# Seven tiles of an MLP's first stage multiplied in F32 without parts, with loads and casts of the late stage moved

**Profiler page.** One profiled execution on the slowest core, in us unless ns is written; L12 is line 12 of the kernel. 1 busy time (PEld: TensorE's weight loads), 2 busy tenths in 40 slices (PEclk: granted clock), 3 DMA queues, 4 the chain that ended last, 5 costly groups with the idle time before them and its releaser, 6 DMA issues.

```text
span 808.7 us, 16840 instructions
## 1 busy us (share of the span) xinstructions
PE 752.4 (93%) x6123; PEld 630.4 (78%) x6123; DVE 568.1 (70%) x1188; ACT 456.4 (56%) x978; POOL 129.5 (16%) x145
## 2 busy tenths in 40 slices
PE   5997999999999998999999889999989999999994
PEld 4862577745776653459998789999989999999993
DVE  4638999999574436865789988888875444966444
ACT  4547655511286565767548787767775344843440
POOL 0797453300000001000000112212100000001000
PEclk9999999999999999999999999999999999999998
DMA  8455429999829999744056679998744555557551
GB/s 325 144 167 161 137 105 350 390 394 374 295 62 357 318 328 389 242 138 160 14 180 206 163 186 228 250 214 234 181 154 135 181 172 170 177 171 224 171 167 56
DMA packets 79021, 171.28 MB, mean 212 GB/s; under 512 B 10019, under 2 KB 15652, under 8 KB 78564
## 3 DMA queue, kind: packets, MB, share of 16 engines
q1 hardware_dynamic: 69092, 141.35, 52.2%
q0 software_dynamic: 7264, 18.37, 9.8%
q10 hardware_dynamic: 2592, 10.59, 3.8%
HBM read 165.60 MB, written 4.67 MB: 211 GB/s over the span
## 4 chain that ended last, share of the span: by engine, by line
PE 65%; DVE 10%; DMA 10%; POOL 7%; ACT 5%; issue 3%; SPq 1%; DVEq 0%; ACTq 0%; POOLq 0%
PE bank L2344 21%; PE bank L2354 12%; PE bank L1904 6%; PE bank L2144 5%; PE bank L2325 5%; POOL regX L641 4%; DMA A_raw<-in_w_mlp 4%; PE bank L2014 4%; PE bank L2120 3%; PE bank L2049 3%; DMA w_raw<-in_w_mlp 2%; DVE h_rest L1759 1%; DMA regX<-in_cv 1%; DMA regQ<-in_ck 1%; PE bank L2242 1%
## 5 line engine op out<-in xcount | busy, mean ns | idle before, releaser
L2344 PE MATMUL bank<-h_rest,w_hi 128*128 128x272 f32 x512 | 148.2, 290 | 0.0
L1763 DVE TENSOR_TENSOR w_lo<-w_raw,w_hi 128x1024 fp32r<-128x1024 f32 x64 | 78.1, 1226 | 73.9 <-ACT w_hi L1095 73.9
L1095 ACT CAST w_hi<-w_raw 128x1024 fp32r<-128x1024 f32 x64 | 66.8, 1049 | 76.2 <-DMA w_raw<-in_w_mlp 76.2
L2344 PEld LDWEIGHTS bank<-h_rest,w_hi 128*128 128x128 f32 x512 | 97.2, 190 | 0.0
L2344 PE MATMUL bank<-hn_hi,w_hi 128*128 128x272 f32 x256 | 74.9, 293 | 2.5 <-DVE w_lo L1763 2.5
L2344 PE MATMUL bank<-hn_hi,w_lo 128*128 128x272 f32 x256 | 74.5, 291 | 0.0
L2344 PE MATMUL bank<-hn_lo,w_hi 128*128 128x272 f32 x256 | 73.8, 288 | 0.7 <-DVE w_lo L1763 0.7
L2344 PE MATMUL bank<-hn_lo,w_lo 128*128 128x272 f32 x256 | 73.6, 288 | 0.0
L1904 PE MATMUL bank<-regR,wring 128*128 128x272 f32 x256 | 62.6, 398 | 0.0
L1904 PEld LDWEIGHTS bank<-regR,wring 128*128 128x128 f32 x256 | 47.5, 190 | 11.4 <-issue 2.4
L2344 PEld LDWEIGHTS bank<-hn_hi,w_hi 128*128 128x128 f32 x256 | 49.1, 192 | 3.1 <-DVE w_lo L1763 2.9
(11 more groups left out here) (332 smaller groups left out, 2083.7 us busy)
## 6 DMA issues: line engine op xcount, KB each, us to landing
w_raw<-in_w_mlp SPq DMA_DIRECT2D x80, 512.0 KB, 3.6
arena<-in_ck SPq DMA_DIRECT2D x96, 256.0 KB, 4.7
arena<-in_cv SPq DMA_DIRECT2D x96, 256.0 KB, 4.3
S_raw<-in_w_mlp SPq DMA_DIRECT2D x64, 256.0 KB, 4.2
regQ<-in_ck SPq DMA_DIRECT2D x32, 256.0 KB
regX<-in_cv SPq DMA_DIRECT2D x32, 256.0 KB, 4.0
S_raw<-in_w_mlp POOLq DMA_DIRECT2D x32, 256.0 KB, 5.4
wring<-in_w_in ACTq DMA_DIRECT2D x12, 512.0 KB, 5.3
```

What stands on the lines that cost most here:

```text
L1095: nc.scalar.copy(w_hi[i % 4][:, :], w_raw[i % 4][:, :]).then_inc(w_hi_rd, 1)
L1763: vec.tensor_tensor(w_lo[i % 4][:, :], w_raw[i % 4][:, :], w_hi[i % 4][:, :].bitcast(F32), ALU.subtract).then_inc(w_lo_rd, 1)
L2344: ins = pe.matmul(out, lhs[s][:, k * P:(k + 1) * P], rhs(k), start=(first and k == 0 and i == 0), stop=(last and k == KT - 1 and i == 2))
```

**Starting point.**

| | before |
|---|---|
| time, median of 3 | 809.71 us (808.61 to 809.95) |
| the profiled execution, its own time | 810.54 us |
| its span in the trace | 808.7 us |
| TensorE matmul busy | 752.4 us (93%) |
| VectorE busy | 568.1 us (70%) |
| ScalarE busy | 456.4 us (56%) |
| granted TensorE clock, mean | 0.989 of full speed |

**Reference program.**

```python
x = x + _rmsnorm(mix, g_post_mix)
f = jnp.square(jax.nn.relu(_rmsnorm(x, g_pre_ffn) @ w_ff1)) @ w_ff2
x = x + _rmsnorm(f, g_post_ffn)
```

**Change tried.** Tiles 3 to 9 of the first stage are multiplied in F32 from the loaded weights and the normalized input, 8 matmuls for a tile in place of 24; their casts on ScalarE and subtractions on VectorE are left out. Since the input is still read in F32, the sums T1 and T4 are written to places of their own, not over it. In the late stage, A22 signals on the semaphores of slots 2 and 3 and no longer on those of S4, its first two blocks are loaded later, S4 is loaded before S2, and S2 of the last tile has a third place. ScalarE casts S1 right behind S2, and S3 ahead of the C12 hidden tile; VectorE makes the low part of S3 behind the U1 sum. The first piece of the second matrix, into slot 0, is loaded after M5 of tile 14 and no longer after M6 of tile 15, and its two parts are made ahead.

```diff
+WHOLE = range(3, 10)
+def split_tiles(j):
+    return sum(i not in WHOLE for i in range(j + 1))
 def split_block(name, n):
-    return HT + 5 * n + LATE.index(name) + 1
+    return split_tiles(HT - 1) + 5 * n + LATE.index(name) + 1
...
-        a11_at = [("wring", 3 * PIECE), ("scp", 0)]
+        a11_at = [("wring", 3 * PIECE), ("scp", 0), ("wgate", BLOCK)]
...
         def place(name, n):
+            if name == "S2":
+                return 2 if n == HT - 1 else n % 2
...
+        t1 = h22[:, KT + KH:HT, :]
+        t4 = h12[:, 0:KH, :]
...
             def load(name, n):
-                block, landed = {"S2": ("A11", a11_in), "S4": ("A12", late_in), "A22": ("A22", late_in), "S1": ("A22", s1_base), "S3": ("A11", s3_base)}[name]
+                block, landed = {"S2": ("A11", a11_in), "S4": ("A12", late_in), "A22": ("A22", piece_in[2:]), "S1": ("A22", s1_base), "S3": ("A11", s3_base)}[name]
...
-                    for name in ("S1", "S3", "S2", "S4", "A22"):
+                    for name in ("S1", "S3", "S2", "S4"):
                         load(name, 0)
...
             eng.wait_ge(prod_mm, done("M2", 14))
-            load("A22", 1)
+            load("A22", 0)
...
-            for j in range(HT):
+            for j in range(HT - 2):
                 eng.wait_ge(prod_mm, done("M6", j))
+                if j == 0:
+                    load("A22", 1)
                 if j + 2 < HT:
+                    load("S4", j + 2)
+                    if j + 2 == HT - 1:
+                        eng.wait_ge(prod_mm, done("M5", j))
                     load("S2", j + 2)
-                    load("S4", j + 2)
...
+            eng.wait_ge(prod_mm, done("M5", HT - 2))
             piece(0, FT)
+            eng.wait_ge(prod_mm, done("M6", HT - 1))
             piece(1, FT + 1)
...
             def round_block(name, n):
                 if name == "S3":
                     eng.wait_ge(s3_in[n % 2], 16 * (n // 2 + 1))
+                elif name == "A22":
+                    eng.wait_ge(piece_in[2 + n % 2], 16 * (HT // 4 + n // 2 + 1))
...
                 keep_m1(j)
-                if j + AHEAD < HT:
+                if j + AHEAD < HT and j + AHEAD not in WHOLE:
                     round_piece(j + AHEAD)
...
                 round_block("A22", j)
+                if n == HT:
+                    round_last_piece(0)
                 if j >= 1:
                     late_hidden("C21", j - 1)
                 if n < HT:
                     round_block("S2", n)
+                    round_block("S1", n)
                 if j + 2 < HT:
                     negate(j + 2)
                 if j >= 1:
                     late_hidden("C22", j - 1)
                 if n < HT:
-                    round_block("S1", n)
+                    round_block("S3", n)
+                else:
+                    round_last_piece(1)
                 if j >= 1:
                     late_hidden("C12", j - 1)
                 if n < HT:
-                    round_block("S3", n)
                     round_block("S4", n)
-                else:
-                    round_last_piece(0)
-                    round_last_piece(1)
...
-                vec.tensor_tensor(b11, b12, b11, ALU.subtract).then_inc(t_rd, 1)
+                vec.tensor_tensor(t1[:, k, :], b12, b11, ALU.subtract).then_inc(t_rd, 1)
...
-                vec.tensor_tensor(b21, b21, t2[:, k, :], ALU.subtract).then_inc(t_rd, 1)
+                vec.tensor_tensor(t4[:, k, :], b21, t2[:, k, :], ALU.subtract).then_inc(t_rd, 1)
...
             def s4(n):
-                eng.wait_ge(late_in[n % 2], 32 * (n // 2 + 1))
+                eng.wait_ge(late_in[n % 2], 16 * (n // 2 + 1))
...
-                if j + AHEAD < HT:
+                if j + AHEAD < HT and j + AHEAD not in WHOLE:
                     rest_of_piece(j + AHEAD)
...
                 if n < HT:
                     rest_of_block("S2", n)
                     rest_of_block("S1", n)
-                    rest_of_block("S3", n)
+                else:
+                    rest_of_last_piece(0)
                 add("U1", j)
                 if n < HT:
+                    rest_of_block("S3", n)
                     rest_of_block("S4", n)
...
+                    if j in WHOLE:
+                        eng.wait_ge(piece_in[s], 16 * (j // 4 + 1))
+                    else:
+                        eng.wait_ge(w_lo_rd, split_tiles(j))
...
+                if j in WHOLE:
+                    for k in range(KH):
+                        at = slice(BLOCK * second + k * P, BLOCK * second + (k + 1) * P)
+                        ins = pe.matmul(bank[2 * (j % 3) + second][:, 0:HALF], w_raw[s][:, at], hn_f32[0][:, KH * second + k, :],
+                                        start=(k == 0), stop=(k == KH - 1))
+                    ins.then_inc(prod_mm, 1)
+                    return
```

More of the change, by code:

```diff
@@ L119 @@
 HIDDEN = 4 * HT
-SPLIT = 6 * HT
+SPLIT = 5 * HT + split_tiles(HT - 1)
 SCP_AT = {1: 0, 2: 256, 3: 640}
@@ L486, in value_f32 @@
         def value_f32(name, k):
-            first, second = hn_f32
-            return {"T1": first[:, k, :], "T2": t2[:, k, :], "T3": second[:, k, :], "B22": second[:, KH + k, :], "T4": first[:, KH + k, :]}[name]
+            second = hn_f32[1]
+            return {"T1": t1[:, k, :], "T2": t2[:, k, :], "T3": second[:, k, :], "B22": second[:, KH + k, :], "T4": t4[:, k, :]}[name]
         block = ctx.enter_context(nc.Block())
@@ L1090, in round_last_piece @@
             def round_last_piece(i):
-                eng.wait_ge(piece_in[i % 4], 16 * (4 + i // 4 + 1))
+                eng.wait_ge(piece_in[i % 4], 16 * ((HT // 4 if i % 4 < 2 else HT // 4 + HT // 2) + i // 4 + 1))
                 if i >= 4:
@@ L1627, in rest_of_piece @@
             def rest_of_piece(n):
-                eng.wait_ge(w_hi_rd, n + 1)
+                eng.wait_ge(w_hi_rd, split_tiles(n))
                 vec.tensor_tensor(w_lo[n % 4][:, :], w_raw[n % 4][:, :], w_hi[n % 4][:, :].bitcast(F32), ALU.subtract).then_inc(w_lo_rd, 1)
@@ L1640, in values @@
                 eng.wait_ge(hn_f, KT + 2 * k + 2)
-                vec.tensor_tensor(b11, b12, b11, ALU.subtract).then_inc(t_rd, 1)
+                vec.tensor_tensor(t1[:, k, :], b12, b11, ALU.subtract).then_inc(t_rd, 1)
                 eng.wait_ge(t_rd, 4 * k + 1)
-                vec.tensor_tensor(t2[:, k, :], b22, b11, ALU.subtract).then_inc(t_rd, 1)
+                vec.tensor_tensor(t2[:, k, :], b22, t1[:, k, :], ALU.subtract).then_inc(t_rd, 1)
                 vec.tensor_tensor(b12, b12, b22, ALU.subtract).then_inc(t_rd, 1)
                 eng.wait_ge(t_rd, 4 * k + 2)
-                vec.tensor_tensor(b21, b21, t2[:, k, :], ALU.subtract).then_inc(t_rd, 1)
+                vec.tensor_tensor(t4[:, k, :], b21, t2[:, k, :], ALU.subtract).then_inc(t_rd, 1)
             def rest_of_values(name, first=0, last=KH):
@@ L1851, in _ @@
                 if n == HT:
-                    rest_of_last_piece(0)
                     rest_of_last_piece(1)
@@ L2364, in first_product @@
                 else:
-                    eng.wait_ge(w_lo_rd, j + 1)
+                    if j in WHOLE:
+                        eng.wait_ge(piece_in[s], 16 * (j // 4 + 1))
+                    else:
+                        eng.wait_ge(w_lo_rd, split_tiles(j))
                     if j >= 3:
                         eng.wait_ge(m1_rd, j - 2)
+                if j in WHOLE:
[5 more added lines that the diff above has]
+                    return
                 product(2 * (j % 3) + second, w_hi[s][:, cols], w_lo[s][:, cols], lambda k: hn_hi[:, KH * second + k, c],
```

**Predicted.** The prediction took TensorE as nearly full and waiting for VectorE in the stretch the change touches. It summed +1.2 - 2.9 - 1.4 = -3.1 us to 806.5 us, range 803.2 to 809.8, with chance 0.70 of faster.

**After the run.** Faster: a run takes 0.54% less time than it did.

The changed kernel takes 805.68 us (median of 7, 805.28 to 806.36); the kernel before, run beside it, 809.95 us. The ratio is 0.9946, interval 0.9926 to 0.9966, so the change is worth 4.4 us, between 2.8 and 6.0. The profiled execution has a span of 803.4 us, against 808.7 before.

What follows compares the result with a forecast made beforehand.

Steps and rivals of the forecast that it cites:

- +1.2 in the first stage: First stage: F32 tiles cost TensorE 4.9 us over seven tiles, of which about 1.2 us shows at the stage's end.
- -2.9 in the late one: Late stage: S4 no longer waits for the next A22 block, so 2.9 of the 3.6 us of waits go.
- -1.4 in the last: Last stage: slot 0 is loaded sooner and ScalarE stands less, so 1.4 of the 2.3 us of waits go.
- VectorE's own work alone sets tile 13 from there: First stage: after the reciprocal at 441.04, VectorE's own work, left unchanged, sets tile 13 at 459.30.
- TensorE pays 0.7 us a tile: First stage: 8 F32 matmuls take 3.72 us against 3.02 for 24 in parts, 0.70 us more per tile.
- the 8 us freed on VectorE buy nothing: First stage: VectorE's 8 us of saved subtractions lie ahead of the work that sets tile 13 and buy nothing.
- the path that the forecast named: First stage: M2 of tile 6 ends 1.2 us later and starts piece 10's load, whose rounding stands ahead of the root.
- the mechanism named: Last stage: with slot 0 loaded sooner, slot 1's piece has the queue alone and ScalarE stands less, 1.4 us.
- The way to be wrong that was named: Late stage: A22, loaded later, becomes the wait; VectorE's order still stalls TensorE; about 812 us, chance of slower 0.13.

**Why the prediction was right, and where its terms were off.**

The prediction said 806.5 us, 3.1 us below the kernel before, as +1.2 in the first stage, -2.9 in the late one and -1.4 in the last. The measured time is 805.68, 4.4 below (2.8 to 6.0). The direction, the range and where the gain comes from held. Two of the three terms were too small, in opposite directions: the late stage gained 2.7 us more than forecast, the first lost 2.1 more, so that the total came as near as it did in part by luck. (The sum gives 806.6 us from the 809.7 before; the 806.5 is 0.1 off.)

**The cause of the gain is the late stage.** In the profiled execution it went from 126.63 to 121.07 us. Two things together did that, shown by runs of their own: A22 on semaphores of its own, so that VectorE's subtraction for S4 does not wait for a block that is needed only a tile later (alone 2.6 us faster, 1.1 to 4.1); and with it S1's cast right behind S2's and S3's cast and subtraction moved (together 5.0 us faster, 3.1 to 6.9, late stage 121.26 us). The order alone gave no clear gain (1.3 us, with an interval that holds zero), and TensorE's waits for A22's low part were still 3.9 us. In the kernel before, VectorE stood 8.8 us of the late stage at S4's subtraction for the load of A22; with the semaphores that row is gone.

**The late term was mis-sized: 2.9 forecast, 5.6 measured.** The step that failed was to take a stall's cost from the row of idle time, 3.6 us, and to give the changed order nothing. With the semaphores alone the row fell by just the 2.9 us of the forecast, from 3.6 to 0.7, but the stage by 1.8 (126.63 to 124.8, a fall of the clock left out); the order added on top brought 3.5 more. The row hides this because matmuls overlap: each takes about 0.29 us and they start 0.126 us apart. So idle time, which counts only when none is in flight, leaves out part of each stall. At one A22 wait two matmuls start at 482.97 and 483.90, 0.93 us apart, where the row says 0.64 idle; the loss is 0.93 - 0.13 = 0.80, and the next records follow a further 0.1 us late. A start that is late by less than 0.29 - 0.13 = 0.16 us leaves no row at all, and with the semaphores alone there were two of about that size, 0.16 and 0.1 us, in nearly every tile: VectorE's round took 7.80 us, TensorE's work 7.58. The order took away VectorE's wait of 0.36 us for the cast of S1, and the round fell to 7.38. The weight loads tell it better, in the stretch of the late stage before and after:

```profile
470.58:597.21 126.63, 122.92 (x961) 121.11 (x961) 108.30 (x225) 94.58 (x209) 23.56 (x27) 1.00 0.83 209
```

```profile
472.00:593.07 121.07, 120.95 (x961) 120.73 (x961) 108.64 (x225) 94.91 (x209) 23.63 (x28) 1.00 0.86 220
```

The second busy column is the weight loads (PEld), the first the matmuls (PE). Before, matmuls are missing for 126.63 - 122.92 = 3.7 us and weight loads for 5.5; the stage then got 5.6 us shorter. The Trainium skill, on its page "Perfetto Trace Analysis", section "Identifying the Most-Contended Engine", says that matmul busy time is not a good measure of how close TensorE is to its peak, because pipelined instructions look smaller in a trace, and names the busy share of the weight loads as one to use instead. By that rule the late stage had 5.5 us to gain, and the trace agrees with its 5.6.

**The first stage: 1.2 us longer forecast, 3.3 measured in the profiled execution.** The forecast was that the F32 tiles end later, that the load of piece 10 and behind it the reciprocal for the second half come 1.2 us later, and that VectorE's own work alone sets tile 13 from there. The reading that TensorE pays 0.7 us a tile was right (3.67 us a tile against 3.02), and so was the claim that the 8 us freed on VectorE buy nothing: with the F32 tiles alone the kernel was 1.9 us slower (0.3 to 3.6) and the first stage 1.27 us longer. VectorE's timeline in the kernel before and in the changed one (start, duration in us, engine, line, operation, idle time before and what ended it):

```profile
441.04 1.85 DVE L1298 RECIPROCAL lx<-lx 128x272 f32<-128x272 f32 x1 [0.18 <-ACT lx L751]
```

```profile
439.95 1.85 DVE L1318 RECIPROCAL lx<-lx 128x272 f32<-128x272 f32 x1 [4.47 <-ACT lx L768]
454.38 0.79 DVE L1672 TENSOR_TENSOR hn_lo<-arena,hn_hi 128x272 fp32r<-128x272 f32 x2 [0.91 <-ACT hn_hi L1177]
```

Counted from tile 0 (412.45 and 410.56 us), the reciprocal came at 28.59 us before and at 29.39 in the changed kernel: 0.8 us later by the path that the forecast named. Two steps were left out. First, VectorE's own work is not the only bound behind it: piece 13 loads after M2 of tile 9 and took 6.5 us, ScalarE's cast of T2 stands behind that piece's cast, and VectorE stood 0.9 us for it, where the kernel before has no such wait; the two make 1.7 us. With F32 only in tiles 7 to 9, which the forecast's reasoning had as free, that wait was 0.67 us and tile 13 came 1.15 us later than with no F32 tile. Second, in the profiled execution TensorE's clock fell behind the wait before tile 13 and cost 1.5 us; whether it does so in most executions was not tried. With the F32 tiles alone the reciprocal came 0.95 us later, T2's cast added 0.24, and the clock did not fall, so that the 1.27 us there lie near the 1.2 forecast in part by luck.

What the F32 tiles cost the change as a whole is more than that: with everything else changed but no F32 tile the kernel was 7.0 us faster than before (5.0 to 9.0), with them 4.4, which makes 2.6 us. The rest of the change shortens the first stage by 0.8 us, likely because A22's first block is no longer loaded among the pieces, and the F32 tiles eat that.

**The last stage: 1.4 us forecast, 1.2 measured, not quite by the mechanism named.** The forecast was that the first piece of the second matrix, loaded sooner into slot 0, leaves the queue to slot 1's piece, and that TensorE waits less for ScalarE's casts. Slot 1's piece did load alone (3.65 us, 4.29 before), and TensorE's wait for the third piece shrank from 2.3 to 1.4 us. But a wait of 1.2 us for the fourth piece showed behind it, the same casts on ScalarE one link further on. In the kernel before it was hidden by the low clock of the microseconds ahead of it; where that did not fall, with the F32 tiles alone, the two waits were 2.3 and 1.1 us. No run moved the load into slot 0 by itself, but the three traces with that part of the change have a last stage of 210.1 to 210.3 us, the five without it 211.2 to 211.6.

The way to be wrong that was named, that A22 itself becomes the wait because it is loaded later, did not come: TensorE has no wait for it in the changed kernel.

**What to carry to other kernels.**

Where two blocks share a semaphore, the earlier one to be used waits for both; look whether the wait that ends last names a load that is not needed yet, and then whether the order of the engine behind it has slack, since here either repair alone gave half or nothing. Size a TensorE stall by the distance between the starts of the two matmuls around it, or by the idle time of the weight loads, and compare the period of the engine that feeds it with TensorE's work per tile. Work taken off an engine counts only in the stretch where that engine is the one waited for: here 8 us of VectorE's work went away ahead of that stretch, and what was left of the step was its price on TensorE.

**What the runs showed of the hardware that was not expected.**

Behind short waits TensorE's granted clock fell to the lower of its two levels for some three microseconds in some executions, and behind the same waits not in others. The wait of 1.96 us at the start of the late stage stands in all eight traces; the clock fell behind it in one. The wait of 2.25 us for the third piece of the last stage stands in five; the clock fell behind it in three. Before tile 13 it fell behind 1.84 us in the changed kernel and not behind 1.85 with F32 in tiles 7 to 9.

The price was 1.5 us where TensorE was the bound from there on (60 matmuls from tile 13 took 9.35 us, and 7.82 before). In the last stage, where a second wait followed, it was next to nothing: 60 matmuls behind the wait took 9.16 us in the kernel before, with the fall, and 9.07 with the F32 tiles alone, without it. So one trace with a fall and one without can differ by a third of what this change is worth.

A plain F32 matmul of 128x128 by 128x272 left two records, 0.229 us apart, against three fp32r matmuls at 0.126 us each: 0.46 us against 0.38 for the same product.
